# Adaptive sums brought to channels by transposes and a VectorE reduction in a hybrid attention and pooling step

## What was changed

Instead of a product with `sel`, four transposes bring `part` to channels, so that `o_ps` holds for each channel all 128 rows (512 columns in all); VectorE then adds the four groups with one `tensor_reduce` into the new tile `adaT` in SBUF, waits for it (`link`), and goes on with the bias as before, from `adaT`. `sel` and its 9 columns of the constants are gone.

```diff
-    consts = place("consts", [P, 9 * KT + P + 9 + 24 + 4 + 4 + 2])
+    consts = place("consts", [P, 9 * KT + P + 24 + 4 + 4 + 2])
...
-    ident, sel, bT, psc, skp, sks = (consts[:, a:b] for a, b in CONST_PARTS)
+    ident, bT, psc, skp, sks = (consts[:, a:b] for a, b in CONST_PARTS)
...
+    adaT = place("adaT", [P, 36])
...
                 for m in range(4):
-                    mm = pe.matmul(o_ps[:, 9 * m:9 * m + 9], part[:, a % 2, P * m:P * (m + 1)], sel[:], start=True, stop=True)
+                    mm = pe.transpose(o_ps[:, P * m:P * (m + 1)], part[:, a % 2, P * m:P * (m + 1)], ident[:])
                 mm.then_inc(sel_done, 1)
...
                 ks = slice(2 * a, 2 * a + 2)
-                sums = o_ps[:, 0:36].rearrange("p (k s) -> p k s", s=9)
+                groups = o_ps.rearrange("p (k g s) -> p k s g", g=4, s=32)[:, :, 0:9, :]
+                sums = adaT.rearrange("p (k s) -> p k s", s=9)
+                link(dve.tensor_reduce(sums, groups, AX.X, ALU.add))
                 for m, (dst, one) in enumerate(((shT, 0.0), (s1T, 1.0))):
```

More of the change, by code:

```diff
@@ L209 @@
 assert max(WO_HIGH_AFTER) == LAST_PROJ and 3 * KT * CW == KT * TOK and 3 * D == KT * CW
-CONST_ENDS = list(itertools.accumulate((9 * KT, P, 9, 24, 4, 4, 2)))
+CONST_ENDS = list(itertools.accumulate((9 * KT, P, 24, 4, 4, 2)))
 CONST_PARTS = list(zip(CONST_ENDS, CONST_ENDS[1:]))
@@ L1579, in tables @@
     ident = np.eye(P, dtype=np.float32)
[L1580 to L1584, removed]
+    return cos, np.ascontiguousarray(sin), ident
 def kernel(x_prompt, x_sample, cache_k, cache_v, state_pool, c_prompt, c_sample, w_ada, b_ada, w_in, attn_sinks, w_pool,
@@ L1592 @@
     A = np.asarray
-    cos, sin, ident, sel = tables()
+    cos, sin, ident = tables()
     perm = head_dims()
@@ L1601 @@
         "x_all": np.concatenate([A(x_prompt)[0], A(x_sample).reshape(-1, D)], 0).reshape(TILES, P, D),
-        "consts_d": np.concatenate([c_all.T.reshape(KT, P, 9).transpose(1, 0, 2).reshape(P, 9 * KT), ident, sel, A(b_ada)[0].reshape(24, P).T,
+        "consts_d": np.concatenate([c_all.T.reshape(KT, P, 9).transpose(1, 0, 2).reshape(P, 9 * KT), ident, A(b_ada)[0].reshape(24, P).T,
                                     A(pool_scale)[0].reshape(4, P).T, np.repeat(sinks.reshape(4, 2).T, QB, axis=0),
```

## The program it belongs to

```python
def _front(x, c, pos, w_ada, b_ada, w_in):
    mod = jax.nn.silu(c) @ w_ada + b_ada
    shift, scale, gate = jnp.split(mod, 3, axis=-1)
    h = (_layer_norm(x) * (1.0 + scale[:, None, :].astype(jnp.float32))
         + shift[:, None, :].astype(jnp.float32)).astype(x.dtype)
    proj = h @ w_in
    ...
```

## Baseline

| what | value |
|---|---|
| time, median of 3 runs | 435.41 us (435.06 to 436.1) |
| the profiled execution | span 434.0 us; its own device time, if it is one of the three, is not marked (435.06, 435.41, 436.1) |
| TensorE busy (PE) | 419.0 us, 97% |
| VectorE busy | 269.1 us, 62% |
| ScalarE busy | 128.3 us, 30% |
| GpSimd busy | 129.8 us, 30% |
| chain that ended last | PE 88%, DVE 4%, DMA 2%, ACT 2%, issue 1% |
| granted TensorE clock, 20 to 65 us | 1.00 of full speed |

### Profiler output for the unedited kernel

How to read it: one execution, slowest core, us unless ns; L and a number is a source line. 1 busy time by engine, 2 the same in 40 slices (tenths; PEclk the granted TensorE clock), 3 DMA queues, 4 the chain that set the end, 5 groups by cost and what they waited for, 6 DMA issues and landing times.

```text
span 434.0 us, 6742 instructions
## 1 busy us (share of the span) xinstructions
PE 419.0 (97%) x2616; PEld 368.9 (85%) x2616; DVE 269.1 (62%) x535; ACT 128.3 (30%) x314; POOL 129.8 (30%) x103
## 2 busy tenths in 40 slices
PE   7799999999999999999999999999999999999993
PEld 3477888989999999898999998999978888888883
DVE  6655683411127667737666465685594988888875
ACT  3747632111210002434245162362481000000000
POOL 1268642202223210284241322521004333333300
PEclk9899999999999999999999999999999999999998
DMA  8999600608211311202100120102582122222231
GB/s 286 424 416 409 258 2 0 243 0 284 99 50 42 108 48 50 54 8 51 22 35 8 48 56 8 49 2 56 107 286 98 56 98 91 86 82 83 89 146 48
DMA packets 22824, 47.59 MB, mean 110 GB/s; under 512 B 11205, under 2 KB 13637, under 8 KB 21481
## 3 DMA queue, kind: packets, MB, share of 16 engines
q1 hardware_dynamic: 22792, 47.16, 31.4%
HBM read 41.71 MB, written 6.36 MB: 111 GB/s over the span
## 4 chain that ended last, share of the span: by engine, by line
PE 88%; DVE 4%; DMA 2%; ACT 2%; issue 1%; SPq 1%; POOL 1%; DVEq 0%; POOLq 0%; ACTq 0%
PE proj_ps L721 15%; PE proj_ps L723 15%; PE proj_ps L722 15%; PE proj_ps L855 8%; PE proj_ps L856 8%; PE proj_ps L857 8%; PE s_ps L585 3%; PE s_ps L761 3%; DMA wada<-w_ada 2%; PE s_ps L784 2%; PE proj_ps L711 2%; PE proj_ps L679 1%; PE proj_ps L666 1%; DVE wo_lo L1349 1%; PE proj_ps L667 1%
## 5 line engine op out<-in xcount | busy, mean ns | idle before, releaser
L721 PE MATMUL proj_ps<-h_hi,w_hi 128*128 128x384 f32 x384 | 133.7, 348 | 0.0
L723 PE MATMUL proj_ps<-h_hi,w_lo 128*128 128x384 f32 x384 | 129.3, 337 | 0.0
L722 PE MATMUL proj_ps<-h_lo,w_hi 128*128 128x384 f32 x384 | 129.3, 337 | 0.0
L1468 POOL TENSOR_TENSOR w_lo<-w_raw,w_hi 128x1024 fp32r<-128x1024 f32 x16 | 41.1, 2570 | 139.6 <-ACT w_hi L994 139.5
L721 PEld LDWEIGHTS proj_ps<-h_hi,w_hi 128*128 128x128 f32 x384 | 72.4, 189 | 2.9 <-issue 1.1
L722 PEld LDWEIGHTS proj_ps<-h_lo,w_hi 128*128 128x128 f32 x384 | 72.5, 189 | 0.8
L723 PEld LDWEIGHTS proj_ps<-h_hi,w_lo 128*128 128x128 f32 x384 | 72.4, 188 | 0.0
L855 PE MATMUL proj_ps<-wo_hi,m_hi 128*128 128x512 f32 (+1 forms) x152 | 58.8, 387 | 0.8 <-DVE mixed L1242 0.8
L856 PE MATMUL proj_ps<-wo_lo,m_hi 128*128 128x512 f32 (+1 forms) x152 | 58.5, 385 | 0.0
L857 PE MATMUL proj_ps<-wo_hi,m_lo 128*128 128x512 f32 (+1 forms) x152 | 58.4, 384 | 0.0
L1237 DVE SCALAR_TENSOR_TENSOR mixed<-th,proj_ps 128x384 f32<-128x384 f32 x24 | 13.3, 553 | 53.7 <-ACT th L1008 53.7
(11 more groups left out here) (193 smaller groups left out, 603.2 us busy)
## 6 DMA issues: line engine op xcount, KB each, us to landing
w_raw<-w_in SPq DMA_DIRECT2D x18, 512.0 KB, 5.4
wada<-w_ada SPq DMA_DIRECT2D x8, 1024.0 KB, 19.1
xs<-x_all SPq DMA_DIRECT2D x9, 512.0 KB, 8.4
xf<-x_all SPq DMA_DIRECT2D x9, 512.0 KB, 4.0
wada_late<-w_ada SPq DMA_DIRECT2D x2, 2048.0 KB, 8.0
y_out<-yr SPq DMA_DIRECT2D x8, 512.0 KB, 2.9
wo_raw<-w_out SPq DMA_DIRECT2D x4, 512.0 KB, 3.4
wo_rest<-w_out SPq DMA_DIRECT2D x4, 512.0 KB, 8.7
```

Of the source, the lines that this page charges most:

```text
L721: pe.matmul(bank[:, 0:CW], w_hi[:, w, k, :], hi, start=(k == 0), stop=False)
L722: pe.matmul(bank[:, 0:CW], w_hi[:, w, k, :], lo, start=False, stop=False)
L723: mm = pe.matmul(bank[:, 0:CW], w_lo[:, w, k, :], hi, start=False, stop=(k == KT - 1))
L1468: pool.tensor_tensor(w_lo[:, b % 2], w_raw[:, b % RAW], w_hi[:, b % 2].bitcast(F32), ALU.subtract).then_inc(wlo_done, 1)
```

## Measured

Slower: a run takes 0.56% more time than it did.

| | before | after |
|---|---|---|
| time, median | 435.09 us (434.3 to 436.1, 6 runs) | 437.68 us (436.64 to 437.94, 6 runs) |
| ratio to before | | 1.0056 (95% interval 1.0045 to 1.0067) |
| profiled execution | span 434.0 us | 437.83 us, span 436.0 us |
| TensorE busy | 419.0 us | 419.4 us |
| VectorE busy | 269.1 us | 272.6 us |

The change makes the kernel 2.6 us slower by the medians (437.68 - 435.09). The forecast was 435.9 us, 434.9 to 437.1, and no measurable difference; the measured time lies above its range. The six runs of before include the three of the table ahead of the prediction.

A forecast was written before the change was run, and what follows sets the result against it. The prediction took TensorE to bound the kernel, busy 419.0 of 434.0 us. Its terms for the four modulations, 0.34 + 0 + 0 + 0.17 = +0.5 us, gave 435.9 us, range 434.9 to 437.1.

The forecast's parts named there:

- A modulation is done about 0.34 us later: At each of four modulations on VectorE: the added reduction costs 0.30 us and the wait for its link some 0.04 us.
- The first modulation lies on the chain: At the first modulation: TensorE's products release s1T, which the first projection products need, so its 0.34 us counts in full.
- On TensorE I expect nothing: Four swaps of selection products for transposes: both 8 records, 0.88 or 0.98 us against 0.87, each swap worth about 0.
- The second and third stay off the chain: Second and third modulations: TensorE goes straight on with other products (third assumed the same), so each adds 0.
- The fourth, of which half was to pass on: Fourth modulation, in a stage where TensorE does wait: about half of its 0.34 us passes on, 0.17 us.
- After the first 60 us nothing lets TensorE catch up: Rest of the program after 60 us: no catching up, so a delay of TensorE's early stream moves the end.
- The rival that all four reductions are waited for: All four modulations: no slack behind h_hi, 4 x 0.34 = 1.4 us on top, 436.8 us; chance of slower 0.26.

## Looking back

### Why the prediction was wrong

The main cause: the change puts the sums in SBUF, and the VectorE instruction that adds the bias to them (it gives shT) then has two inputs in SBUF. The first of these meets a GpSimd instruction that started 0.11 us sooner and also reads SBUF (w_lo, the low part of a block of weights), and takes 2.27 us instead of 0.18. With the sums of the reduction left in PSUM and all else as changed, the kernel took 434.47 us instead of 437.68; with the sums in SBUF but GpSimd's instruction behind the first modulation, 434.26 us; and with the old products kept and only a copy of the sums to SBUF, 437.39 us. So the meetings with GpSimd, and the low TensorE clock that followed the first, cost 3.2 us (437.68 - 434.47), and the rest of the change gives 0.6 us back.

- "A modulation is done about 0.34 us later" failed. The reduction was sized well (estimate 0.30 us, measured 0.302 in the median) and so was the link (0.04 us). The step that failed is the silent one behind it, that the bias additions cost what they did before, wherever their inputs lie. Trace and diff held the signs: the diff moves one input from PSUM to SBUF, GpSimd was at work on w_lo during the first modulation already (21.42 to 23.79 us, the bias addition at 21.54), and two small VectorE instructions later in the trace of before took over 2 us, each beside another w_lo. The first modulation came not 0.34 but about 2.4 us later than its transposes alone would give (0.34 and 2.1 of waiting).
- "The first modulation lies on the chain" was right, and it is why the wait counted: TensorE stood idle for 2.43 us before the first projection product.
- A cost that the forecast did not have at all is the granted clock. After that idle time it was 0.50 for about 3.4 us, and the products there lost some 1.6 us (1.24 us of delay before them, 2.86 behind). With eight more filler matmuls in the gap and the wait of VectorE unchanged, the clock stayed at 1.00 there and the time fell to 436.01 us. Why the clock falls after one wait and not after another stays open.
- "On TensorE I expect nothing" was wrong, on the favourable side. The row of eight transpose records in 0.87 us was two groups of four transposes, not one: a transpose is one record and a product with the selection matrix two. A group of transposes takes 0.44 to 0.47 us, where one of products takes 0.79 to 0.98. That is about 0.4 us a group, 1.6 us in four, and part of it became new waiting. With the sums left in PSUM, so without the meeting, the change is faster than before by 0.13% (interval 0.03% to 0.23%), 0.6 us.
- "The second and third stay off the chain" held as far as the traces show. The fourth, of which half was to pass on, can't be seen in the time: its 0.66 us stayed in the kernel with GpSimd moved, and that kernel took 434.26 us, no more than the one in which all four are short (434.47 us).
- "After the first 60 us nothing lets TensorE catch up" was right: from 66 us on both traces take 370.0 us to the end.
- The rival that all four reductions are waited for (436.8 us) came nearer to the measured time, but for a reason that isn't the measured one.

The sum of the two profiled executions is: 1.24 us of delay at the first projection product (2.5 us later modulation, of which 0.34 are new work, 2.1 the wait, and less than 0.1 a copy that VectorE was still at when the transposes ended, against 1.26 us by which TensorE was ahead there: 0.84 us because of a spell at the low clock that the profiled execution of before had at 15.2 to 18.6 us, 0.42 us through the shorter transposes), 1.6 us of low clock behind it, and about 0.9 us given back by 66 us, of which the second and third groups of transposes are 0.8 us. That leaves 2.0 us. The medians differ by 2.6 us, since the execution of before that was profiled took longer than its median: its span was 434.0 us, and the median span of before is 433.3.

### What to carry to other kernels

Here a small VectorE instruction cost its elements only as long as its two inputs in SBUF didn't meet GpSimd at work. When a change moves an operand from PSUM to SBUF, look in the timeline of GpSimd for what runs at that moment, and price the instruction at the rest of that instruction. Left in PSUM, an intermediate of 36 columns had no such price. And a wait of TensorE is worth more than its own length where the granted clock falls behind it, so read the clock of the next microseconds along with the wait.

When records are counted to compare two ways of doing a thing, first find out from the code how many instructions one row stands for.

### What the runs showed of the hardware

- A VectorE instruction on 18 elements was held for up to 2.1 us by a GpSimd instruction on 1024. The kernel before had it too, off the path: its VectorE timeline has two such instructions of 15 and 3 elements (start, duration, what).

```profile
210.10 1.21 DVE L1250 SCALAR_TENSOR_TENSOR sA<-sB,uext 128x1009 f32<-128x1009 f32 x1
211.23 2.35 DVE L1251 TENSOR_TENSOR sA<-fix,uext 128x15 f32<-128x15 f32 x1
...
287.67 2.25 DVE L1249 TENSOR_TENSOR fix<-sB,invc 128x3 f32<-128x3 f32 x1
```

GpSimd's w_lo ran there from 210.42 to 213.55 and from 287.51 to 289.91 us, and the two instructions end at 213.58 and 289.92; at other times the same lines take 0.15 to 0.17 us. Such a pair of values in one group of rows is the mark to look for. The wait goes the other way too. The w_lo at 210.42 started in the middle of the instruction on 1009 elements, which ran to 211.31, and took 0.73 us more than the one at 287.51:

```profile
210.42 3.13 POOL L1468 TENSOR_TENSOR w_lo<-w_raw,w_hi 128x1024 fp32r<-128x1024 f32 x1 [10.24 <-ACT w_hi L994]
...
287.51 2.40 POOL L1468 TENSOR_TENSOR w_lo<-w_raw,w_hi 128x1024 fp32r<-128x1024 f32 x1 [8.90 <-ACT w_hi L994]
```

- A product in f32 with 9 moving columns is 2 records (32 for 16 products), a transpose in f32 with 128 is 1 (16 for 16), and a group of four transposes takes about half as long (0.44 and 0.47 us against 0.79 and 0.88).
- The clock after an idle TensorE is not decided by the length of the wait alone: 2.43 us in one execution were followed by the lower level, 1.97 us in another (with the sums copied) were not, and in the execution of before a spell at the lower level began at about 15.2 us, in the last of three waits of 0.97, 1.35 and 0.71 us. What else decides it stays open.
